# A decoder layer whose tokens go through the later stages in two passes, with the first pass's gathers beside the second

### What does this kernel compute?

```python
proj = rmsnorm(x) @ w_in                      # one projection, 7,176 columns
o_a  = gated_delta(silu(conv(qkv_a)), ...)    # a recurrence over the tokens, chunk after chunk
o_b  = retention(rope(q_b), rope(k_b), v_b)   # another one
m    = sigmoid(sel_a) * (gated_norm(o_a) @ w_br_a) + sigmoid(sel_b) * (gated_norm(o_b) @ w_br_b)
h    = x + m @ w_out
# PEER, for each token of h:
q    = rmsnorm(h) @ w_q                       # 8 heads, two halves of 128
s    = q . keys                               # 128 scores for each half; top 16 of each, then top 16 of 256 pairs
eidx, gate = 16 experts of 16,384 for each head, softmax of their scores
coef = gate * gelu(rmsnorm(h) . u_tab[eidx])  # 128 rows of 4 KB for each token
y    = rmsnorm_final(h + sum(coef * v_tab[eidx]))   # and 128 rows of v_tab
```

### Which lines change?

Norm, both projections and the side columns are still computed for all tokens, with weights passed once; their results for tokens 256 to 519 go to buffers of their own (`pre_late`, `v_late`, ...). Every other stage takes a group of tokens: `EARLY` (tiles 0 and 1) or `LATE` (tiles 2, 3 and the samples). `EARLY` passes through all stages up to the queries. Then `LATE` does the same, and each of its stages gets a share of the gather work: at marked places in its instruction streams each engine does its part of the next gather steps (`bg`). `branches`, `w_out` and `queries` pass their weights twice, once for each group. One step is one `peer_u` gather and, from step 48 on, some `peer_v` gathers; up to step 256 there are 112 of the latter. `finish` does the steps that are left. A stage of 2 chunks carries its state to the stage of the other 2.

```diff
-HALF = T // 2
+FIRST = 2 * P
+SPLIT = (slice(0, FIRST), slice(FIRST, T))
+STEPS_BESIDE = {"open": 16, "conv": 22, "delta": 50, "delta_s": 22, "gate_a": 7, "rotate": 9, "ret": 9, "ret_s": 22,
+                "gate_b": 11, "branches": 24, "w_out": 16, "norm2": 8, "queries": 32}
...
+EARLY, LATE = Group(0, 1), Group(2, 3, 4)
...
-def delta_prompt(k, a, o, pre, k_tok, v_tok, beta, logd):
+def delta_prompt(k, a, o, g, pre, k_tok, v_tok, beta, logd, S, bg=Idle()):
...
-    NCH = 4
+    NCH = g.chunks
...
                         n += 1
+                        bg.pe(pe, 0.2 + 0.6 * n / STEPS)
...
+                        bg.dve(dve, 0.2 + 0.6 * n / STEPS)
...
+class Experts:
+    HELD = 2 * PH
+    START, LAG = 3 * TOPK, 3 * TOPK // 2
+    HALFWAY, V_HALFWAY = 2 * HK, 7 * TOPK
+    LATER = 3
+    STEPS = SLOTS + LAG
+    BEHIND = {"pool": 0, "dve": 5, "act": 5, "pe": 5}
...
+    def wanted(self, n):
+        if n < self.START:
+            return 0
+        if n < self.HALFWAY:
+            return (n + 1 - self.START) * self.V_HALFWAY // (self.HALFWAY - self.START)
+        if n < self.SLOTS:
+            left = self.SLOTS - self.LAG - self.V_HALFWAY
+            return self.V_HALFWAY + (n + 1 - self.HALFWAY) * left // (self.SLOTS - self.HALFWAY)
+        return n + 1 - self.LAG
+
+    def allot(self, steps):
+        self.start, self.end = self.end, self.end + steps
+        return self
+
+    def until(self, engine, part):
+        stop = min(self.STEPS, max(0, self.start + int((self.end - self.start) * part) - self.BEHIND[engine]))
+        first, self.done[engine] = self.done[engine], max(self.done[engine], stop)
+        return range(first, self.done[engine])
...
+    def pool(self, pool, part=1.0):
+        for n in self.until("pool", part):
+            u, i = divmod(n, TOPK)
+            if n < self.SLOTS:
+                if i == 0 and u < self.SAMPLE:
+                    pool.wait_ge(self.idx_ready, self.place[u] + 1)
+                if i == 0 and u == self.SAMPLE:
+                    pool.wait_ge(self.sample_in, 32)
+                wait(pool, self.dotted, n - RING + 1)
+                pool.indirect_dma_start(self.u_row[:, n % RING, :], None, self.a["peer_u"][0],
+                                        bass.IndirectOffsetOnAxis(ap=self.index_of(n), axis=0)).then_inc(self.u_loaded[n % RING], 16)
+            for m in self.downs[n]:
+                wait(pool, self.v_done, m - RING + 1)
+                pool.indirect_dma_start(self.v_row[:, m % RING, :], None, self.a["peer_v"][0],
+                                        bass.IndirectOffsetOnAxis(ap=self.index_of(m), axis=0)).then_inc(self.v_loaded[m % RING], 16)
...
+    def dve(self, dve, part=1.0, also=None):
+        for n in self.until("dve", part):
+            u, i = divmod(n, TOPK)
+            if n < self.SLOTS:
+                self.dot(dve, n)
+            here = self.after.get(u, ())
+            if here and i % (4 // len(here)) == 1:
+                turn = i // (4 // len(here))
+                self.retrieve(dve, here[turn // 4], turn % 4)
+            if i == 4 + self.LATER and 1 <= u <= self.SAMPLE + 1:
+                self.weigh(dve, u - 1)
...
+            ex = feed_forward(EARLY, y_hi, y_lo)
+        steps = STEPS_BESIDE
...
+                convolve(k, a, o, LATE, pre_late, None, k_tok, v_tok, ex.allot(steps["conv"]))
+                delta_prompt(k, a, o, LATE, pre_late, k_tok, v_tok, beta, logd, S_delta, ex.allot(steps["delta"]))
+                delta_sample(k, a, o, LATE, pre_late, v_tok, beta, logd, ex.allot(steps["delta_s"]))
+                gate_and_turn(k, a, "gate_a", LATE, v_tok, gate_a_late, a["gn_a"], DK, *oa, bg=ex.allot(steps["gate_a"]))
...
+                branches(k, a, LATE, oa, ob, side_dram[:, 2 * H:SIDE, :], y_hi, y_lo, ex.allot(steps["branches"]))
+                c0.close()
+                feed_forward(LATE, y_hi, y_lo, ex)
+        finish(k, a, o, ex, h_store, again)
```

More of the change, by code:

```diff
@@ L138, in wait, with __init__, col, pool @@
     eng.wait_ge(sem, value)
+class Group:
+    def __init__(self, *tiles):
+        self.tiles, self.rows = tiles, [ROWS[t] for t in tiles]
+        self.at, self.n = tiles[0] * P, sum(ROWS[t] for t in tiles)
+        self.span = slice(self.at, self.at + self.n)
+        self.chunks = sum(r == P for r in self.rows)
+        self.prompt = self.chunks * P
+        self.samples = NS in self.rows
+        self.name = "ab"[int(self.samples)]
+    def col(self, t):
+        return slice(t * P, t * P + self.rows[t])
+EARLY, LATE = Group(0, 1), Group(2, 3, 4)
+class Idle:
+    def pool(self, eng, part=1.0):
+        pass
+    pe = act = dve = pool
 class Core:
     def __init__(self, nc, ctx):
-        self.nc, self.ctx = nc, ctx
+        self.nc, self.ctx, self.names = nc, ctx, {}
+    def unique(self, name):
+        self.names[name] = self.names.get(name, 0) + 1
+        return name if self.names[name] == 1 else f"{name}_late"
     def sb(self, name, shape, dt=F32, ctx=None, side=None):
-        return (ctx or self.ctx).enter_context(self.nc.sbuf_tensor(name, shape, dt, side=side))
+        return (ctx or self.ctx).enter_context(self.nc.sbuf_tensor(self.unique(name), shape, dt, side=side))
     def sem(self, name):
-        self.sems.append(self.nc.alloc_semaphore(name=name))
+        self.sems.append(self.nc.alloc_semaphore(name=self.unique("s_" + name)))
         return self.sems[-1]
@@ L164, in phase, with staggered @@
     return run
-def staggered(*stages):
-    for s in range(NT + len(stages) - 1):
+def staggered(rows, beside, *stages):
+    last = len(rows) + len(stages) - 1
+    for s in range(last):
         for n, stage in enumerate(stages):
-            if 0 <= s - n < NT:
-                stage(s - n, ROWS[s - n])
+            if 0 <= s - n < len(rows):
+                stage(s - n, rows[s - n])
+        beside((s + 1) / last)
 def flat(t):
@@ L325, in _ @@
                     pool.wait_ge(gain_loaded, 16)
-                    for t, r in enumerate(ROWS):
+                    for t, r in enumerate(rows):
+                        bg.pool(pool, (t + 0.5) / count)
                         pool.wait_ge(scaled, t + 1)
@@ L481, in split @@
                     w_free(dve, job, result0, least, i, b)
[L482 to L501, removed]
+                    dve.tensor_tensor(wlo[b][:, :, :], raw[b][:, :, :],
+                                      whi[b][:, :, :].bitcast(F32), ALU.subtract).then_inc(w_lo_done, 1)
+                for p in plan():
+                    chunks(dve, p[0], p[1], lambda i, b: split(*p, i, b))
             @block.gpsimd
@@ L626, in take, with on_sync, on_gpsimd, quarters @@
         wait(act, self.stored[n % 2], 16 * (n // 2))
-        act.activation(self.result[n % 2][:, 0, h * HALF:(h + 1) * HALF], self.k.pb[6 + h][:, 0:HALF],
+        ts = SPLIT[h]
+        act.activation(self.result[n % 2][:, 0, ts], self.k.pb[6 + h][:, 0:ts.stop - ts.start],
                        ACT.Copy).then_inc(self.taken, 1)
+class NoSide:
+    halves, quarter = 0, 0
+    def on_sync(self, sp, other_loads=None):
+        if other_loads is not None:
+            other_loads()
+    def on_gpsimd(self, pool):
+        pass
+    def quarters(self, pe, count):
+        pass
+    def round(self, act, n):
+        pass
+    def take(self, act, q):
+        pass
+    def on_scalar(self, act, first=0, last=None):
+        pass
 def side_column(tile):
@@ L760, in convolve @@
         turned, copied = k.sem("kv_turned"), k.sem("kv_copied")
-        side = Side(k, "cv", ctx)
-        FIRST = side.halves
+        side = NoSide() if g.samples else Side(k, "cv", ctx)
+        HALVES = side.halves
         AHEAD = 2
@@ L782, in _ @@
                 side.on_gpsimd(pool)
+                bg.pool(pool)
             def copy_tokens(pe, which):
-                for t, r in enumerate(ROWS):
-                    q = t + (0 if which else NT)
+                for t, r in enumerate(g.rows):
+                    q = t + (0 if which else NTG)
                     if q >= 2:
@@ L930, in delta_prompt @@
         kd_done = k.sem("dp_kd_done")
-        side = Side(k, "dp", ctx)
+        side = NoSide() if g.samples else Side(k, "dp", ctx)
+        STEPS = LEVELS * NCH
         bank = lambda n: k.pb[n].rearrange("p (h t) -> p h t", h=H)
@@ L1016, in _ @@
                     c = slice(t * P, (t + 1) * P)
-                    if t:
-                        pe.wait_ge(s_done, t)
+                    carried = t > 0 or not FRESH
+                    if carried:
+                        wait(pe, s_done, t)
                         for h in range(H):
@@ L1047, in _ @@
                     else:
-                        side.take(act, t - 1)
+                        side.take(act, 0)
+                        side.take(act, 1)
+                    bg.act(act, 0.2 * (t + 1) / NCH)
                 act.wait_ge(prep_done, NCH)
@@ L1239, in gate_and_turn @@
     nb = W // 512
+    rows, NTG = g_.rows, len(g_.rows)
     with ExitStack() as ctx:
```

(95 more changed lines are left out.)

1334 lines of the change are left out of this document (763 added, 571 removed).

### What does the profiler show before the change?

How to read it: one execution, slowest core, us unless ns; L and a number is a source line. 1 busy time by engine, 2 the same in 40 slices (tenths; PEclk the granted TensorE clock), 3 DMA queues, 4 the chain that set the end, 5 groups by cost and what they waited for, 6 DMA issues and landing times.

```text
span 2565.1 us, 24977 instructions
## 1 busy us (share of the span) xinstructions
PE 1955.5 (76%) x8692; PEld 1204.1 (47%) x8692; DVE 1360.3 (53%) x2783; ACT 576.7 (22%) x1167; POOL 1248.0 (49%) x1083
## 2 busy tenths in 40 slices
PE   4998698769786876958877677777777777777678
PEld 3988698469644876953322222222222222222222
DVE  2145453531556434794556566656666656666441
ACT  4223122022101324222221121211122112222211
POOL 0011110010103002367777777777778777777774
PEclk8998799679877987989999999999999999999999
DMA  3311110232131422699999999999999999999997
GB/s 103 101 49 44 45 51 13 70 113 66 52 120 53 165 99 91 214 328 375 401 369 364 365 391 381 369 360 379 378 392 349 369 368 383 381 395 374 353 377 281
DMA packets 247130, 636.91 MB, mean 248 GB/s; under 512 B 21071, under 2 KB 106383, under 8 KB 246626
## 3 DMA queue, kind: packets, MB, share of 16 engines
q0 software_dynamic: 149760, 545.33, 56.2%
q1 hardware_dynamic: 97258, 90.18, 11.2%
HBM read 617.59 MB, written 17.93 MB: 248 GB/s over the span
## 4 chain that ended last, share of the span: by engine, by line
DMA 20%; POOL 19%; PE 11%; issue 7%; DVE 3%; ACT 0%; POOLq 0%; DVEq 0%
DMA v_row<-in_peer_v,ex_eidx 20%; POOL v_row L1661 10%; POOL ex_u_row L1656 9%; PE ps L1712 9%; DVE ex_u_row L1870 2%; PE ps L535 1%; PE ps L536 1%; PE ps L537 1%; DVE ex_w_lo L1804 0%; ACT ex_w_hi L1739 0%; DVE ex_hot L1853 0%; DVE ex_hot L1855 0%; DVE ex_res L1857 0%; ACT ex_keysT L1771 0%; PE ps L1694 0%
## 5 line engine op out<-in xcount | busy, mean ns | idle before, releaser
L1712 PE MATMUL ps<-v_row,ex_spread 128*128 128x512 f32 (+1 forms) x2080 | 1034.5, 626 | 375.4 <-DMA v_row<-in_peer_v,ex_eidx 343.6
L1870 DVE CUSTOM_DVE_ANT_0 ex_u_row<-ex_u_row,x_ffn 128x1024 f32<-128x1024 f32 x512 | 626.3, 1227 | 517.6 <-DMA ex_u_row<-in_peer_u,ex_eidx 513.6
L1712 PEld LDWEIGHTS ps<-v_row,ex_spread 128*128 128x128 f32 (+1 forms) x2080 | 360.5, 191 | 1032.0 <-DMA v_row<-in_peer_v,ex_eidx 722.3
L1661 POOL DMA_INDIRECT v_row<-in_peer_v,ex_eidx x512 | 586.1, 1145 | 160.3 <-issue 87.8
L1656 POOL DMA_INDIRECT ex_u_row<-in_peer_u,ex_eidx x512 | 549.6, 1073 | 212.5 <-issue 149.9
L1756 ACT ACTIVATE ex_spread<-square,ret_tables 128x128 f32<-128x128 f32 (+1 forms) x520 | 184.4, 393 | 691.0 <-PE ps L1712 441.8
L1750 ACT ACTIVATE ret_tables<-ret_tables 128x16 f32<-128x16 f32 (+1 forms) x33 | 7.1, 216 | 427.2 <-DVE ret_tables L1870 427.2
L328 POOL TENSOR_TENSOR x_ffn<-norm_xn,norm_gains_row 128x1024 f32<-128x1024 f32 (+1 forms) x5 | 14.0, 2811 | 179.5 <-ACT norm_xn L283 179.5
L584 POOL TENSOR_TENSOR dp_w_lo<-dp_w_raw,dp_w_hi 128x1024 fp32r<-128x1024 f32 x8 | 19.2, 2407 | 165.5 <-ACT dp_w_hi L610 165.5
L535 PE MATMUL ps<-proj_b_whi,x_lo 128*128 128x256 f32 (+1 forms) x320 | 90.7, 284 | 9.4 <-DVE proj_b_wlo L476 9.4
L584 POOL TENSOR_TENSOR cv_w_lo<-cv_w_raw,cv_w_hi 128x1024 fp32r<-128x1024 f32 x7 | 17.5, 2503 | 153.2 <-ACT cv_w_hi L610 153.2
(11 more groups left out here) (394 smaller groups left out, 3594.7 us busy)
## 6 DMA issues: line engine op xcount, KB each, us to landing
wq_raw<-in_peer_wq SPq DMA_DIRECT2D x16, 512.0 KB, 7.4
ex_u_row<-in_peer_u,ex_eidx POOLq DMA_INDIRECT x512, 6.3
v_row<-in_peer_v,ex_eidx POOLq DMA_INDIRECT x512, 6.3
proj_a_raw<-in_w_in SPq DMA_DIRECT2D x7, 1024.0 KB, 5.0
proj_b_raw<-in_w_in SPq DMA_DIRECT2D x7, 1024.0 KB, 5.3
dp_w_raw<-in_w_in SPq DMA_DIRECT2D x8, 512.0 KB, 4.2
S_sample<-in_state_ret SPq DMA_DIRECT2D x1, 4096.0 KB
out_ret_s<-S_sample SPq DMA_DIRECT2D x4, 1024.0 KB, 4.5
```

The source lines that it names most:

```text
L1661: pool.indirect_dma_start(v_row[:, n % RING, :], None, a["peer_v"][0], bass.IndirectOffsetOnAxis(ap=index_of(n), axis=0)).then_inc(v_loade ...
L1712: ins = pe.matmul(k.pv[t % 2][0:r, c, :], spread[:, n % RING, 0:r], v_row[:, n % RING, c * 512:(c + 1) * 512], start=first, stop=last)
L1870: dve.tensor_tensor_reduce(u, u, x, 1.0, 0.0, ALU.mult, ALU.add, coef[:, n:n + 1]).then_inc(dotted, 1)
```

### How fast was the old version?

| | before |
|---|---|
| device time, median of 3 | 2556.68 us (2554.65 to 2584.17) |
| the profiled execution | 2566.85 us, span 2565.1 us |
| PE / DVE / ACT / POOL busy | 1955.5 / 1360.3 / 576.7 / 1248.0 us |
| first gather issued | 1047.33 us |
| gathers' queue | 545.33 MB, 56.2% of the 16 DMA engines' span |
| mean rate over the span | 248 GB/s |
| granted clock, mean | 0.926 |

### What was expected?

The prediction took VectorE's ordered stream to bound the stretch beside the second group, and the gathers the part after it. First gather 708 + stretch 805 + remaining gathers 959 + drain 18 = 2490 us, range 2390 to 2620 us (8 in 10).

### Faster or slower?

The kernel now needs 4.4% more time.

| | before | after |
|---|---|---|
| median of 10 runs | 2565.75 us | 2681.88 us (2662.59 to 2689.67) |
| after / before | | 1.0435, 95% interval 1.0398 to 1.0472 |
| span of the profiled execution | 2565.1 us | 2677.3 us |
| PE / DVE / ACT / POOL busy | 1955.5 / 1360.3 / 576.7 / 1248.0 us | 1967.9 / 1396.1 / 639.4 / 1223.4 us |
| first gather issued | 1047 us | 735 us |

The first rows of after are its busy time per stretch, in the columns of the earlier trace rows: norm and first projection, stages of the first group to `gate_a`, second projection, the other stages of the first group up to the first gather, the stretch in which gathers lie beside the second group, and the gathers that are left.

The account below looks back on a forecast made before the run.

Parts of the forecast that it names:

- The gather rate: Gathers with busy DMA engines: 1.40 us for each gather of 0.524 MB, at 374 GB/s.
- 685 gathers left after the stretch: After the second group's stages: 685 gathers at 1.40 us each, 959 us, and some 18 us of drain.
- The first gather at about 708 us: Start of the gathers: norm and projections stay at 164 + 124 us, the first group's other stages take 205 + 215 us.
- The second group's stages alone: Stages beside which 248 gather steps run: without the gather work they would take about 600 us.
- The stretch of 248 gather steps beside these stages: Second group with 355 gathers: VectorE's ordered stream takes 720 us, with waits for TensorE and barriers 805 us.
- the right rival: Second group: stages wait for rows, so stages and gather work add up, stretch 1030 us, whole 2715 us; slower side 0.18.
- slower by over 2%: Whole kernel: the outcome of a time more than 2% above the kernel before, given a chance of 0.18.
- The estimated VectorE share of the steps: Beside the second group on VectorE: 248 dots take 304 us and index searches for 16 units 125 us.

### Why was the prediction wrong?

It forecast 2490 us, faster, with 2390 to 2620 us as its range; the time is 2681.88 us against 2565.75 us before. The main cause is that the second group's stages and the gather work woven into their streams cover little of each other's time: apart they take 462 and 453 us, together 799 us, so the overlap saves 116 us. A second pass through the later stages costs about twice that. With both passes kept, but the gather work (200 steps) taken out from beside the second group's stages, the kernel took 2804.7 us against 2573.4 us before, 231 us more. In the two traces, 249 us apart, the stages up to the second norm are 158 us longer, the queries 108 us (109 us before, 80 and 137 us now, with 16 and 32 steps beside them), and the rest, nearly all gathers, is 17 us shorter. The gather work put back beside the stages then gives back about 120 us (2804.7 less 2681.9 us), where more than 231 us were needed.

Point by point:

- **The gather rate, 1.40 us for one gather of 0.524 MB when the DMA engines are full, and 685 gathers left after the stretch.** Right: 959 + 18 us were forecast and 952 us measured. That part is bound by the gathers: up to 2600 us the DMA share was 1.01, which is full.
- **The first gather at about 708 us.** Nearly right: 735 us. The stages of the first group took 235 + 212 us where 205 + 215 us were estimated. The prediction said that the delta rule with two chunks doesn't halve, since it hides less of its chain. It took 144 us of the former 204 us. All of the side columns still lie beside it, though: the second group's delta rule, also with two chunks but without them, took 101 us. If the side columns cost these 43 us in the 204 us as well, four chunks alone took about 161 us and two take 101 us, more than half. That estimate agrees with the prediction; no run shows it directly.
- **The second group's stages alone, about 600 us with the ends of both queries.** Nearly right: convolution to second norm took 462 us with nothing beside them, and the rest of the first queries and the second queries 59 and 137 us, these with 16 and 32 steps beside them, 658 us in all. So the price of two passes was in the prediction's own numbers: 708 + 600 + 497 + 959 + 18 = 2782 us without any overlap, against 2804.7 us measured with only these 48 steps overlapped. Up to the second norm, the former stages took 376 + 353 = 729 us for all tokens, in two groups they take 425 + 462 = 887 us. The merging stage is the plain example: 87 us for all tokens, 56 us for the first 256 and 59 us for the other 264; its weights are loaded and split each time.
- **The stretch of 248 gather steps beside these stages, 805 us.** This is the step that failed; it took 990 us. The prediction took the busy time of the fullest engine, VectorE, for the length (720 us, 676 us measured) and added 85 us for waits and barriers. VectorE sat idle for 314 us of the 990. Over the stretch no engine was full: TensorE 619 us, the DMA engines 0.70. About 70 us of that can be put down to the barriers between the stages, by an estimate from the trace: in some stages VectorE is the fullest engine, in others TensorE, and the busy times of the fullest engine of each stage add up to 745 us, not 676. The other 245 us, for which the prediction had 85 us, are left for waits of the engines for one another. The overlap was to save 292 us (600 + 497 less 805) and saved about 120.

Why the busiest engine did not set the length, as we read the runs: a gather step is a chain over four engines (GpSimd issues, VectorE multiplies, ScalarE makes a diagonal, TensorE multiplies), and so is a stage, and both are put into the same ordered streams. At each place where a step is put into one engine's stream, the stage's next instruction there comes later, and the engines that wait for it stand idle, unless their own steps fill just that time. Which engine does the harm differs from stage to stage. In the delta rule it is VectorE first, and TensorE behind it: 158 us with the steps, 158 us when the `peer_v` rows are left out, 143 us when the dots are cut to 16 of 1024 elements, 120 us with both cuts, 101 us without any steps. In the merging stage (`branches`) it is TensorE: 121 us with the steps, 88 us without the `peer_v` rows, 114 us with the short dots. So no single relief brings much. Cutting the dots took 254 us of work off VectorE and 88 us off the stretch; leaving out the `peer_v` rows took 128 us off it, and the rows came back later (2674.3 us in all); both together took 255 us off it. Cutting the gathered `peer_u` rows to a quarter of their bytes took only 36 us off, so contention in the DMA engines is a small part.

A part of the loss was the order, not the work. ScalarE comes to the diagonals behind stage work for which it waits itself (in `branches` 48 us for stage matmuls and 39 us for weights), and TensorE waited for the diagonals, 35 us there and 111 us in the stretch. With TensorE taking its share four steps later and nothing else changed, these waits vanished, the stretch fell by 59 us and the kernel took 2630.7 us, ratio 1.0225 to before in place of 1.0435. That is about half of the loss. With the dots shortened and the `peer_v` rows deferred, in one run, 2543.6 us were reached, below the kernel before (2572.0 us), but work is left out there.

The Trainium skill, "Trainium Architecture — The Big Picture", section "Inside one NeuronCore", says that each engine has its own instruction stream, that they run in parallel, and that they meet only through semaphores. The stretch agrees, and shows what this means for two chains woven into the same streams: a wait for one delays the other too. TensorE's 111 us of waits for diagonals, which belong to the gather steps, held the stages: without them the stretch was 59 us shorter.

The prediction named the right rival, stages and steps that add up, 1030 us for the stretch. It was near the truth (990 us), and "slower by over 2%" got a chance of 0.18. The rival's reason was only half right: the stages were to wait for gathered rows, but VectorE was idle for only 3 us before the dots of the stretch, and TensorE waited for rows for 2 us. The engines waited for one another. Two numbers could have raised the chance. The estimated VectorE share of the steps (304 + 125 us) was over half of the stages' 600 us. And the stages before ran with no engine above about 0.8 of the time, which can be a chain that waits from engine to engine, and not room to be filled.

What stays open: whether another placement of the steps (finer, or with other distances for each engine and stage) could save the 231 us. Only one other distance was tried. It is also open what TensorE's clock adds: alone, the second group's stages had a granted clock of 0.72, where the later stages before had 0.83 and 0.82, and no run held the clock.

### What carries over to other kernels?

When background work is woven into ordered streams beside a chain of stages, the length can be far above the largest busy time and nearer to the sum: here 462 us and 453 us became 799 us. Measure the two apart first, since what splitting a pass costs (231 us here) has to be earned by the overlap. Add up the fullest engine stage by stage where barriers stand between the stages. And try letting a consuming engine trail its producer by more steps: four steps more on one engine were worth 2% here.

### What did the runs show of the hardware that was not expected?

The rate of the gathers went with their mix, at nearly full DMA engines. With 200 `peer_u` to 90 `peer_v` gathers (steps alone) it was 336 GB/s at a DMA share of 0.93; one to one, in the kernel before, 374 GB/s at 0.99; with about 1.4 `peer_v` to each `peer_u` after the change 391 GB/s at 1.01; with 1.8 to each, `peer_v` deferred, 400 GB/s at 1.02. No run took this apart, so that the mix is the cause isn't shown. Deferring 107 `peer_v` gathers made the part behind the stretch 120 us longer (1072 against 952 us), 1.12 us for each and not 1.40.

TensorE's granted clock was 0.78 of full speed over the stretch, between the levels of 1.2 and 2.4 GHz, and 0.99 in the gathers after it; the `peer_v` matmuls took 726 ns in the one and 614 ns in the other. With the `peer_v` matmuls left out of the stretch TensorE was busy for 0.51 of it in place of 0.63, and the clock was lower still, 0.67; in the delta rule it was 0.71 in place of 0.83. That stage still took 158 us.
